# Sample states spread over the first up-projection, and bf16 copies in memory kept for w_up only

### What does this kernel compute?

```python
h = rmsnorm(x, ln1_g); proj = h @ w_in                       # 1024 -> 2560
u, q, fp, i, g, qx = split(proj)
o_x    = cross_attn(qx, mem_k, mem_v)                        # sample: cached keys and values, 256 rows a sequence
S      = exp(A_end)[..., None] * S + einsum("bhsd,bhsv->bhdv", k * exp(A_end - A), v)   # hgrn state, 4 heads of 128 x 128
o      = scores @ v + einsum("bhtd,bhdv->bhtv", q * exp(A), S_before)
x      = x + concat(o_pool, o_hgrn, o_x) @ w_out
ab     = rmsnorm(x, ln2_g) @ w_up                            # 1024 -> 5632
x      = x + (gelu(causal_conv3(ab[..., :2816])) * ab[..., 2816:]) @ w_down
y      = x * rsqrt(mean(x * x) + eps) * lnf_g
```

### Which lines change?

The bf16 copies of w_down, keys and values in DRAM are gone. Their loads read f32 and cast on the way into SBUF; those of w_down move from SyncE's queue to GpSimd's. The 11 casts of w_up are spread over the 12 places where 17 casts stood. The states go one group after each of the blocks j = 1 to 16, with the key and score steps one block earlier and the attention at j = 9 to 12. The multiplication of a state by its decay goes from VectorE, behind the addition, to GpSimd, ahead of it; the decayed key for the update is therefore multiplied by the decay at the end (s_kA2). The two parities of the scores share a PSUM bank, and TensorE waits for each parity of matmuls. The last three blocks of w_up and the pool rows move in between the stores of the states. The sample's second norm moves into the first down-projection.

```diff
     up_d = nc.dram_tensor("up_d", [11, 128, 8, 512], BF16, kind="Internal").ap()
-    dn_d = nc.dram_tensor("dn_d", [128, 22, 1024], BF16, kind="Internal").ap()
-    k_d = nc.dram_tensor("k_d", [128, 16, 2, 256], BF16, kind="Internal").ap()
-    v_d = nc.dram_tensor("v_d", [128, 16, 2, 256], BF16, kind="Internal").ap()
 
     with ExitStack() as es:
...
         s_PT = Q("s_PT", [128, 4, 128], BF16); s_eAe = Q("s_eAe", [128, 4, 16])
-        S0b = [Q("S0b%d" % i, [128, 4, 128], BF16) for i in range(2)]; vblk = [Q("vblk%d" % i, [128, 4, 128], BF16) for i in range(2)]
+        S0b = [Q("S0b%d" % i, [128, 4, 128], BF16) for i in range(2)]; s_kA2 = Q("s_kA2", [128, 4, 128], BF16); vblk = [Q("vblk%d" % i, [128, 4, 128], BF16) for i in range(2)]
...
-                    score_banks.take(pe, ('ss', g8, par), pts_set(g8, par))
-            pp = [banks.tiles[banks.at[('ss', g8, par)]] for par in range(2)]
+                score_bank.take(pe, ('ss', g8), pts_set(g8, 1))
+            p = banks.tiles[banks.at[('ss', g8)]]
             pe.wait_ge(kts_set(g)); pe.wait_ge(in_set(4, 'qx'))
-            for bi in range(2):
-                bq = 2 * g + bi
-                for mc in range(2):
-                    for h in range(4):
-                        rows = slice((h % 2) * 64, (h % 2) * 64 + 64)
-                        col = (bq % 8) * 32 + (mc * 2 + h // 2) * 8
-                        ins = pe.e.matmul(pp[h % 2][:, col:col + 8], lhsT=KTs[g % 2][rows, bi, h // 2, mc * 128:(mc + 1) * 128], rhs=s_qxT[rows, h // 2, bq * 8:bq * 8 + 8], start=True, stop=True)
-                        if bi == 1 and mc == 1 and h >= 2:
-                            ins.then_inc(ss_mm.tick(g, h % 2), 1)
+            for par in range(2):
+                rows = slice(par * 64, par * 64 + 64)
+                for bi in range(2):
+                    bq = 2 * g + bi
+                    for mc in range(2):
+                        for h2 in range(2):
+                            col = par * 256 + (bq % 8) * 32 + (mc * 2 + h2) * 8
+                            ins = pe.e.matmul(p[:, col:col + 8], lhsT=KTs[g % 2][rows, bi, h2, mc * 128:(mc + 1) * 128], rhs=s_qxT[rows, h2, bq * 8:bq * 8 + 8], start=True, stop=True)
+                ins.then_inc(ss_mm.tick(g, par), 1)
+
+                pe.wait_ge(ss_mm(g, par))
...
             pO = banks.tiles[banks.at[('o', 4, 0)]]
             if i % 4 == 0:
                 pe.e.matmul(pO[:, hs], lhsT=s_vtk[:, hs], rhs=s_PT[:, h, :], start=True, stop=False)
-            pZ = state_banks.take(pe, ('zs', i), s0_add(i))
...
             pe.e.matmul(p[:, :], lhsT=onesb[:], rhs=s_osq[:], start=True, stop=True).then_inc(on_mm.tick(4, 0), 1)
 
...
 
             if j == 0:
                 pe_sample_hist()
+                pe_sample_chunk()
+            if j <= 7:
+                pe_sample_keys(j)
             if 1 <= j <= 8:
-                pe_sample_keys(j - 1)
-            if 2 <= j <= 9:
-                pe_sample_scores(j - 2)
-            if 7 <= j <= 10:
-                pe_sample_attn(j - 7)
+                pe_sample_scores(j - 1)
+            if 1 <= j <= 16:
+                pe_sample_state(j - 1)
+            if 9 <= j <= 12:
+                pe_sample_attn(2 * j - 18)
+                pe_sample_attn(2 * j - 17)
+            if j == 9:
+                pe_sample_pool()
             if j == 10:
-                pe_sample_pool(0)
-                pe_sample_pool(1)
                 pe_sample_pool_rows()
-                pe_sample_chunk()
-            if j == 11:
-                for g in range(4, 8):
-                    pe_sample_attn(g)
-            if 12 <= j <= 17:
-                for i in range(16 * (j - 12) // 6, 16 * (j - 11) // 6):
-                    pe_sample_state(i)
-            if j == 18:
+            if j == 17:
                 pe_sample_onorm()
             if j == 19:
                 pe_sample_out()
-            if j == 21:
-                pe_norm('n2', 4, 0, state_banks)
...
+                    if (t, s) == (0, 0):
+                        pe_norm('n2', 4, 0, side_banks)
...
+                if t == 0 and 1 <= j <= 8:
+                    act_sample_keys(j - 1)
...
             dve.e.tensor_tensor(out=s_qAT[:], in0=s_QS[:], in1=s_A[:], op=ALU.mult)
-            dve.e.tensor_tensor(out=s_kAT[:], in0=s_K1[:], in1=s_E2[:], op=ALU.mult)
-            dve.e.tensor_copy(out=s_eAe[:], in_=s_A[:].rearrange("p h (b t) -> p h b t", t=8)[:, :, :, 7]).then_inc(decay_set.tick(4, 3), 1)
+            dve.wait_ge(scan_set(4, 3))
+            dve.e.tensor_tensor(out=s_TH[:], in0=s_K1[:], in1=s_E2[:], op=ALU.mult)
+            dve.e.tensor_copy(out=s_eAe[:], in_=s_A[:].rearrange("p h (b t) -> p h b t", t=8)[:, :, :, 7]).then_inc(scan_set.tick(4, 'end'), 1)
+            dve.wait_ge(scan_set(4, 'end'))
+            dve.e.tensor_copy(out=s_kAT[:], in_=s_TH[:])
+
+            dve.e.tensor_tensor(out=s_kA2[:].rearrange("p h (b t) -> p (h b) t", t=8), in0=s_TH[:].rearrange("p h (b t) -> p (h b) t", t=8),
+                                in1=s_eAe[:].rearrange("p h b -> p (h b)").unsqueeze(2).to_broadcast([128, 64, 8]), op=ALU.mult).then_inc(decay_set.tick(4, 3), 1)
...
             h, b4 = i // 4, (i % 4) * 4
             S = S0f[i % 4][:]
-            dve.wait_ge(d_s0f[i % 4](i)); dve.wait_ge(s0b_set(i)); dve.wait_ge(zs_mm(i))
-            dve.e.tensor_tensor(out=S, in0=S, in1=banks.of('zs', i)[:, :].rearrange("p (b v) -> p b v", b=4), op=ALU.add).then_inc(s0_add.tick(i), 1)
-            dve.wait_ge(s0_add(i)); dve.wait_ge(decay_set(4, 3))
-            dve.e.tensor_tensor(out=S, in0=S, in1=s_eAe[:, h, b4:b4 + 4].unsqueeze(2).to_broadcast([128, 4, 128]), op=ALU.mult).then_inc(s0_set.tick(i), 1)
+            dve.wait_ge(s0b_set(i, 'e')); dve.wait_ge(zs_mm(i))
+            dve.e.tensor_tensor(out=S, in0=S, in1=banks.of('zs', i)[:, :].rearrange("p (b v) -> p b v", b=4), op=ALU.add).then_inc(s0_set.tick(i), 1)
...
+                if t == 0 and 2 <= j <= 17:
+                    dve_s0(j - 2)
+                if t == 0 and j <= 15:
+                    dve_vblk(j)
...
-            if n < 11:
-                pool.e.dma_start(out=up_d[n, :, :, 0:256], in_=cols(w_up, n * 256, (n + 1) * 256)).then_inc(c_up[n // 3].tick(n, 'a'), 16)
-                pool.e.dma_start(out=up_d[n, :, :, 256:512], in_=cols(w_up, 2816 + n * 256, 2816 + (n + 1) * 256)).then_inc(c_up[n // 3].tick(n, 'b'), 16)
-            elif n == 11:
-                pool.e.dma_start(out=k_d[:, :, :, :], in_=ck.rearrange("b (m p) f -> p b m f", p=128)).then_inc(c_k.tick(0), 16)
-            elif n == 12:
-                pool.e.dma_start(out=v_d[:, :, :, :], in_=cv.rearrange("b (m p) f -> p b m f", p=128)).then_inc(c_v.tick(0), 16)
-            else:
-                a, b = 6 * (n - 13), min(22, 6 * (n - 12))
-                pool.e.dma_start(out=dn_d[:, a:b, :], in_=w_dn.rearrange("(k p) n -> p k n", p=128)[:, a:b, :]).then_inc(c_dn.tick(n), 16)
+            pool.e.dma_start(out=up_d[n, :, :, 0:256], in_=cols(w_up, n * 256, (n + 1) * 256)).then_inc(c_up[n // 3].tick(n, 'a'), 16)
+            pool.e.dma_start(out=up_d[n, :, :, 256:512], in_=cols(w_up, 2816 + n * 256, 2816 + (n + 1) * 256)).then_inc(c_up[n // 3].tick(n, 'b'), 16)
+
+        def pool_dn(i):
+            pool.e.dma_start(out=wdn[:, 2 * i:2 * i + 2, :], in_=w_dn.rearrange("(k p) n -> p k n", p=128)[:, 2 * i:2 * i + 2, :]).then_inc(d_dn[dn_batch[i]].tick(i), 16)
 
         def pool_keys(g):
-            pool.wait_ge(c_k(0)); pool.wait_ge(mixh_set(3, 3))
+            pool.wait_ge(mixh_set(3, 3))
             if g >= 2:
                 pool.wait_ge(ks_T(g - 2))
-            pool.e.dma_start(out=kst[g % 2][:], in_=k_d[:, 2 * g:2 * g + 2, :, :]).then_inc(d_k[g % 2].tick(g), 16)
+            pool.e.dma_start(out=kst[g % 2][:], in_=ck[2 * g:2 * g + 2].rearrange("b (m p) f -> p b m f", p=128)).then_inc(d_k[g % 2].tick(g), 16)
 
         def pool_values(g):
-            pool.wait_ge(c_v(0)); pool.wait_ge(mixh_set(3, 3))
+            pool.wait_ge(mixh_set(3, 3))
             if g >= 2:
                 pool.wait_ge(av_mm(g - 2))
-            pool.e.dma_start(out=Vs[g % 2][:], in_=v_d[:, 2 * g:2 * g + 2, :, :]).then_inc(d_vs[g % 2].tick(g), 16)
+            pool.e.dma_start(out=Vs[g % 2][:], in_=cv[2 * g:2 * g + 2].rearrange("b (m p) f -> p b m f", p=128)).then_inc(d_vs[g % 2].tick(g), 16)
 
         def pool_s0(i):
             h, b4 = i // 4, (i % 4) * 4
@@ -1571,6 +1562,10 @@
             if i >= 2:
                 pool.wait_ge(so_mm(i - 2))
             pool.e.tensor_copy(out=S0b[i % 2][:], in_=S0f[i % 4][:]).then_inc(s0b_set.tick(i), 1)
+
+            h, b4, S = i // 4, (i % 4) * 4, S0f[i % 4][:]
+            pool.wait_ge(decay_set(4, 3)); pool.wait_ge(s0b_set(i))
+            pool.e.tensor_tensor(out=S, in0=S, in1=s_eAe[:, h, b4:b4 + 4].unsqueeze(2).to_broadcast([128, 4, 128]), op=ALU.mult).then_inc(s0b_set.tick(i, 'e'), 1)
 
         def pool_program():
```

(118 more changed lines are left out.)

35 lines of the change are left out of this document (10 added, 25 removed).

### What did one profiled run look like?

The page is one execution under the profiler, slowest core; times in us unless marked ns, Lnnn a source line. Parts: engine busy times, 40 slices in busy tenths (PEclk is TensorE's granted clock), DMA queues, the critical chain, the costliest instruction groups (busy, mean ns, idle before and its releaser), DMA issues.

```text
span 989.3 us, 14468 instructions; the slowest of 8 cores (974.4 to 989.3 us)
## 1 busy us (share of the span) xinstructions
PE 835.5 (84%) x4812; PEld 405.8 (41%) x4812; DVE 539.1 (54%) x1009; ACT 464.2 (47%) x746; POOL 66.5 (7%) x92
## 2 busy tenths in 40 slices
PE   2796598698798764897578799999999999998996
PEld 1243243343343452443233344444444444444663
DVE  2354654755745642544685336674466725666453
ACT  5376567567647641354115434544246423332351
POOL 3014021010000010011340000000000000000000
PEclk9989598899989986998779899999999999999998
DMA  8969999999999997942757423010421013000012
GB/s 161 211 93 169 154 120 144 146 190 133 162 186 123 153 199 262 305 158 65 234 159 204 169 107 107 3 41 1 145 69 43 1 43 128 1 1 2 1 61 104
DMA packets 73064, 117.66 MB, mean 119 GB/s; under 512 B 3911, under 2 KB 50646, under 8 KB 71552
## 3 DMA queue, kind: packets, MB, share of 16 engines
q0 software_dynamic: 44144, 38.31, 31.5%
q1 hardware_dynamic: 28848, 78.43, 25.4%
HBM read 123.19 MB, written 44.95 MB: 170 GB/s over the span
## 4 chain that ended last, share of the span: by engine, by line
PE 60%; DMA 18%; ACT 8%; DVE 7%; issue 5%; SPq 1%; POOL 0%; DVEq 0%; ACTq 0%; POOLq 0%
PE ps L705 16%; PE ps L668 14%; PE ps L672 13%; PE ps L332 7%; DMA sb_win<-w_in 5%; PE ps L473 4%; DMA x_d<-sb_xr 4%; DMA sb_kst<-k_d 2%; PE ps L685 2%; DMA sb_xn<-x_d 2%; DMA sb_xr<-x_tok 1%; DMA sb_xn<-x_tok 1%; DMA o_hgrn_s<-sb_S0f 1%; PE ps L326 1%; DVE sb_mixT L1234 1%
## 5 line engine op out<-in xcount | busy, mean ns | idle before, releaser
L668 PE MATMUL ps<-sb_hT,sb_wup 128*128 128x512 bf16 x704 | 175.4, 394 | 1.8 <-DVE sb_hT L1110 1.7
L672 PE MATMUL ps<-sb_hT,sb_wup 128*128 128x512 bf16 x704 | 168.9, 383 | 0.5 <-DVE sb_mT L1399 0.4
L1021 ACT ACTIVATE sb_cbuf<-ps,sb_prm 128x512 f32<-128x512 f32 x88 | 68.3, 776 | 193.4 <-DVE sb_mT L1399 97.3
L705 PE MATMUL ps<-sb_wdn,sb_mT 128*128 128x512 bf16 x704 | 157.1, 383 | 0.1
L332 PE MATMUL ps<-sb_hT,sb_win 128*128 128x512 bf16 x512 | 122.2, 402 | 14.2 <-DVE sb_hT L1110 9.9
L672 PEld LDWEIGHTS ps<-sb_hT,sb_wup 128*128 128x128 bf16 x704 | 69.6, 99 | 87.4 <-issue 7.8
L668 PEld LDWEIGHTS ps<-sb_hT,sb_wup 128*128 128x128 bf16 x704 | 69.5, 101 | 86.5 <-issue 11.8
L705 PEld LDWEIGHTS ps<-sb_wdn,sb_mT 128*128 128x128 bf16 x704 | 68.8, 99 | 81.2 <-issue 3.3
L332 PEld LDWEIGHTS ps<-sb_hT,sb_win 128*128 128x128 bf16 x512 | 51.8, 102 | 83.0 <-issue 30.2
L1413 DVE SCALAR_TENSOR_TENSOR sb_cbuf<-ps,sb_prm,sb_cbuf 128x510 f32<-128x510 f32 x88 | 65.9, 749 | 9.2
L1458 DVE TENSOR_TENSOR sb_xd<-ps,sb_xd 128x512 f32<-128x512 f32 x34 | 23.5, 691 | 85.2 <-PE ps L705 82.4
(11 more groups left out here) (241 smaller groups left out, 1000.4 us busy)
## 6 DMA issues: line engine op xcount, KB each, us to landing
up_d<-w_up POOLq DMA_DIRECT2D x22, 512.0 KB, 72.5
sb_wup<-up_d SPq DMA_DIRECT2D x11, 1024.0 KB, 11.6
sb_xd<-x_d SPq DMA_DIRECT2D x17, 512.0 KB, 3.4
y_tok<-sb_xd SPq DMA_DIRECT2D x17, 512.0 KB, 2.6
sb_xn<-x_tok SPq DMA_DIRECT2D x16, 512.0 KB, 12.9
sb_xr<-x_tok SPq DMA_DIRECT2D x16, 512.0 KB, 15.2
x_d<-sb_xr SPq DMA_DIRECT2D x16, 512.0 KB, 12.2
sb_xm<-x_d SPq DMA_DIRECT2D x12, 512.0 KB, 3.9
```

Source lines behind the costliest of these rows:

```text
L668: ins = pe.e.matmul(pa[:, :], lhsT=wup[:, r, kk, o:o + 128], rhs=hT[:, kk, :], start=(kk == 0), stop=(kk == 7))
L672: ins = pe.e.matmul(pb[:, :], lhsT=wup[:, r, kk, 256 + o:256 + o + 128], rhs=hT[:, kk, :], start=(kk == 0), stop=(kk == 7))
L705: ins = pe.e.matmul(p[:, :], lhsT=m, rhs=wdn[:, kk, c * 512:(c + 1) * 512], start=(kk == 0), stop=(kk == 21))
L1021: act.e.activation(out=cbuf[j % 3][:], in_=banks.of('a', t, j)[:, :], func=AF.Identity, scale=cw(2, j), bias=cb(j)).then_inc(c_id.tick(t, ...
```

### What were the times without the change?

| | us |
|---|---|
| median of 3 runs | 988.86 |
| lowest, highest | 982.22, 1071.95 |
| profiled execution | 990.34 |
| its span on the core shown (the slowest; the others 974.4 to 983.8) | 989.3 |

### Did it help?

The edit hardly moved the run time (+0.49%).

| | before | changed |
|---|---|---|
| median of 20 runs, us | 987.34 | 991.96 |
| lowest, us | 982.22 | 988.12 |
| profiled execution, us | 990.34 | 996.6 |
| its span on the core shown, us | 989.3 (core 2) | 995.1 (core 4) |

The ratio of changed to before is 1.0049, with a 95% interval of 1.0033 to 1.0066. The kernel became half a per cent slower; 940 us had been forecast. Now and then an execution is slow, with half of the cores at a lower clock (1027.96 us once in the 20 of the changed kernel): here and in the experiments such executions count in the medians, but not in the ratios.

A forecast was written before the change was run, and what follows sets the result against it. TensorE was taken to bound the feed-forward part, but not the mixers' end and first up-projection, where the change acts. Terms: 15 + 5 + 25 + 5 - 5 = 45 us, with some upside: 940 us, between 908 and 968.

The forecast's parts named there:

- the upside that it named: Mixers' DMA backlog: some further gain, given no size, beyond the summed 45 us.
- no gain at the keys, and some 5 us lost: Start of first up-projection: keys need twice the bytes, w_up loads come later, w_down loads double; 5 us lost.
- The backlog in the mixers: End of mixers: fewer copies written, so the x1 store and the load behind it fall to about 4 us each; 15 us gained.
- the earlier tiles: Mixer tiles before the last: fewer copies in the DMA backlog gain 5 us.
- the quiet part: Part of the kernel before where a 512 KB load took 3.4 us, against 115.5 us for a w_down cast.
- The packed states: First up-projection, j = 12 to 17: one group per block hides the buffer chain; 25 us, plus 5 us for gaps beside.
- The other side: GpSimd delays each state group 3 us over 16 blocks, w_down ends 15 us late: 63 us lost, about 1,007 us; slower 0.04.

### Why was the prediction wrong?

The forecast was 940 us, 47 us below the 987.34 us of before (45 us by its sum, the rest by the upside that it named); measured were 5 us above. Main cause: the change moves DMA work out of a stage in which it hid into the one stage that waits for it. With the copies dropped and the states left packed the kernel took 1003.3 us, 2.2% more than before; with all copies kept and the states spread as in the change it took 970.0 us, 1% less. Giving the changed kernel bf16 sources of the same number of elements for keys, values and w_down took 25 us off it on the same chip (965.1 against 990.3 us).

So both halves of the sum were off. For the copies the prediction had 15 + 5 us gained and 5 us lost, a gain of 15 us; measured alone they are a loss of 21 us. For the states it had 25 + 5 us; measured with the copies kept they gave 10 to 12 us.

Point by point:

- **The step that failed: "no gain at the keys, and some 5 us lost".** The loads were written off at 5 us for keys, values, w_up and w_down together. With bf16 sources the first up-projection was 14 us shorter and the first down-projection 11 us: 25 us. TensorE waited 22.6 us for keys and values on the mean core (7.1 before) and 13.0 us for w_down (0 before). The prediction named the doubled bytes but gave them no time from rows, though the kernel before already had a key load of 10.98 us in its chain, with half the bytes. (Those 10.98 us were the load's, not TensorE's wait: TensorE waited 4.6 us for keys there.)
- **The backlog in the mixers, 15 us, and 5 us for the earlier tiles.** At the end of the mixers the mechanism was right: TensorE's wait before the last norm fell from 14.9 to 3.3 us on the cores shown, and the first up-projection began 12.4 us earlier on the mean of the cores. The store of x1 took 6.2 us in the median, not the 4 us that the quiet part suggested. The 5 us for the earlier tiles did not come: the last matmul on w_in starts at 308.3 us before and 307.9 us after on the mean of the cores, though the DMA share had fallen from slice 10 on (224 us). The dropped casts had cost those tiles next to nothing.
- **The packed states, 25 and 5 us.** This is the second term that was mis-sized. The waits for cast states and for the masked values (20.1 us) are gone in the changed kernel, as forecast. But with the spread alone the first up-projection became 11.1 us shorter on average, and the whole kernel 1%, or 10 to 12 us, where 30 us had been forecast. The states now stand beside the keys at the start of the stage, where the queues are full: the waits for keys and values rose from 7.1 to 11.3 us even with bf16 copies. Part of a removed wait came back as another; where the rest went no run shows.
- **The other side.** It said that GpSimd's new multiplication, or its issue of w_down's loads, would hold up each group by 3 us and that w_down would end 15 us late. The first half is out as to the multiplication: it takes 1.03 to 1.32 us, and in the changed kernel no other engine is seen to wait for it. The second half came true nearly to the number (a wait of 13.0 us). What came was a time within 2% of before, which had been given 9%, with 4% for a loss of over 2%: the price of w_down stood in the text, but only in this unlikely case, and not in the sum.
- **Order on GpSimd's queue.** Foreseen for the multiplication and for w_down's loads, but not for the keys. The load of key group 3 was issued at 417.24 us, behind a wait of 18.97 us for a store of states, though its buffer had been read at about 390.5 us. In the changed kernel's timeline of GpSimd:
```profile
416.43 0.81 POOL L1558 DMA_DIRECT2D sb_S0f<-shgrn  x1 [18.97 <-DMA o_hgrn_s<-sb_S0f]
417.24 0.76 POOL L1545 DMA_DIRECT2D sb_kst<-ck  x1
```
The Trainium skill, page "DMA: Bandwidth & Descriptors", section "Anatomy of one DMA — SWDGE (gpsimd) path", says that the issuing sequencer does the waiting and the DMA engines do not; the trace agrees, with a key load that is issued 0.81 us after that wait ends and lands 4.3 us later. Issuing the keys one step earlier took 5.9 us off their waits and 9 us off the up-projection, yet the ratio to before (1.0056) cannot be told from the changed kernel's on other chips (1.0049 and 1.0114). With bf16 sources and the same order the store that GpSimd waits for landed in 9.8 us in place of 17.9, so order and full queues act together. How much of the time the order costs stays open.
- **The split between w_down and the rest.** With only w_down's copy put back the ratio was 1.0020: its wait fell to 2.7 us, and the mixers' end came 6 to 8 us later again. So keys and values weigh more: 1.0020 against 0.9895 with all copies kept, where w_down's copy had moved it from 1.0049 or 1.0114.

How the DMA columns could have warned: before, the share was 9 tenths in nearly every slice of the mixers, but TensorE's waits there were mostly for ScalarE and VectorE. Between the first 100 us and 322 us no long transfer stands in the chain of waits. How little the casts cost there shows where they are gone, before first, then the changed kernel (busy us of PE, PEld, DVE, ACT, POOL; clock, DMA share, GB/s):
```profile
322.00:350.00 28.00, 20.39 (x157) 10.72 (x156) 17.43 (x31) 18.73 (x32) 1.52 (x2) 1.00 0.99 156
```
```profile
322.00:350.00 28.00, 19.80 (x152) 10.36 (x148) 19.80 (x36) 18.65 (x33) 1.56 (x2) 1.00 0.26 95
```
The DMA share fell to a quarter, and TensorE did no more. In the stage after, loads of keys and values stood in the chain already before the change. The queue lines of the page say what the bytes cost. Copies kept and states spread, then the changed kernel, then the one with bf16 sources:
```profile
q0 software_dynamic: 45728, 44.08, 33.9%
```
```profile
q0 software_dynamic: 43200, 34.12, 26.9%
```
```profile
q0 software_dynamic: 34624, 34.12, 23.5%
```
These are packets, MB and the share of 16 engines' span. Times the spans (971.3, 995.1 and 967.3 us) they are 329, 268 and 227 us of all engines. The copies cost 102 us of DMA time, of which the mixers felt 8 to 12 us; reading f32 in their place costs 40 us, of which the first up- and down-projection felt 25 us. The changed kernel does less DMA work than the kernel before and is slower.

### What carries over to other kernels?

DMA work is priced by the stage it runs in, and not by its bytes alone: ahead of dropping a staging copy, look at the wait lines of the stage that will do the larger load, and take its time from a load that already stands in the chain there. If a change has two halves, forecast each alone; here the states changed the time by -1% where -3% had been forecast, and the dropped copies by +2.2% where -1.5% had been forecast. Where one engine both waits for stores and issues loads, count from the trace how long each load stands behind such a wait.

### What did the runs show of the hardware that had not been expected?

- A casting load counts in the MB column with what it writes. The changed kernel and the one with bf16 sources both show 34.12 MB on GpSimd's queue, but 43,200 against 34,624 packets and 268 against 227 us of DMA time. A window can thus be full at few GB/s: 199 GB/s at a share of 1.04 in the changed kernel from 525 to 550 us, 275 GB/s at 0.86 in the kernel before.
- The last two of w_down's loads took 21.4 and 23.2 us to land, behind three others that had been issued from 4.6 us earlier on. The Trainium skill, page "DMA: Bandwidth & Descriptors", section "Anatomy of one DMA — SWDGE (gpsimd) path", gives 2.0 us and bytes over 436 GB/s for one transfer. By that the estimate is 4.4 us for one load of 1 MiB of f32; the loads of this trace took longer, 5.5 us for the fastest and 10.5 us for the median of the eleven. None of them is known to have had the DMA engines to itself, so the trace does not test the figure for a lone transfer.
- A wait can be paid twice. After the wait of 10.15 us for w_down eight matmuls took 3.57 us, where eight matmuls of the same size took 1.89 us before it. The granted clock was 1.00 then and 0.51 after the wait, the levels of 2.4 and 1.2 GHz (columns as above):
```profile
531.90:539.50 7.60, 7.60 (x35) 3.13 (x33) 4.48 (x9) 2.59 (x4) 1.43 (x2) 1.00 1.04 172
549.70:553.30 3.60, 3.57 (x8) 1.01 (x8) 0.00 (x0) 1.15 (x2) 0.00 (x0) 0.51 1.09 286
```
